# DeltaNet chunk inverse: 64 by 64 diagonal blocks in quarters of the TensorE array, both chunks in one PSUM bank

**Profile.** The page is one execution under the profiler, slowest core; times in us unless marked ns, Lnnn a source line. Parts: engine busy times, 40 slices in busy tenths (PEclk is TensorE's granted clock), DMA queues, the critical chain, the costliest instruction groups (busy, mean ns, idle before and its releaser), DMA issues.

```text
span 1667.1 us, 27902 instructions; the slowest of 8 cores (1651.8 to 1667.1 us)
## 1 busy us (share of the span) xinstructions
PE 1461.1 (88%) x11414; PEld 909.4 (55%) x11414; DVE 821.5 (49%) x1327; ACT 721.4 (43%) x1400; POOL 546.9 (33%) x582
## 2 busy tenths in 40 slices
PE   3577888888829878888889999999999999999996
PEld 2465777777617667676644444445444444444542
DVE  4566777777624777665632222237631432323421
ACT  2656666777735455666632222246311112112221
POOL 4333544545432433221213333356421212112102
PEclk9787999999969988898889999999999999999998
DMA  8472434444395534430481221024561442433311
GB/s 171 108 126 47 71 58 71 71 58 71 62 191 128 146 84 126 100 64 17 73 175 26 45 32 26 7 71 139 203 221 61 153 138 79 154 109 102 130 61 45
DMA packets 44912, 159.24 MB, mean 96 GB/s; under 512 B 6444, under 2 KB 7696, under 8 KB 43696
## 3 DMA queue, kind: packets, MB, share of 16 engines
q0 software_dynamic: 31328, 110.64, 31.7%
q1 hardware_dynamic: 13456, 46.82, 8.4%
HBM read 191.49 MB, written 36.36 MB: 137 GB/s over the span
## 4 chain that ended last, share of the span: by engine, by line
PE 70%; DVE 12%; ACT 9%; DMA 6%; issue 2%; POOL 1%; POOLq 0%; DVEq 0%; ACTq 0%; SPq 0%
PE psum L106 67%; PE psum L111 2%; ACT glnv L116 2%; ACT L116 2%; DMA wkv<-w_mem_kv 2%; DMA xt<-x_prompt 1%; DVE hS L121 1%; ACT mP L116 1%; DVE gVb L121 1%; DMA geGbc<-decay_h 1%; DVE hth L158 1%; ACT hln L116 1%; DVE gknT L121 1%; DVE gTn L138 1%; DVE gNT L121 1%
## 5 line engine op out<-in xcount | busy, mean ns | idle before, releaser
L106 PE MATMUL psum<-hnT,wfi 128*128 128x512 bf16 (+1 forms) x1760 | 315.8, 342 | 1.7 <-DVE hnT L121 0.9
L106 PEld LDWEIGHTS psum<-hnT,wfi 128*128 128x128 bf16 x1760 | 147.7, 98 | 167.9 <-DMA wfi<-w_ffn_in_h 2.6
L106 PE MATMUL psum<-xnT,wgate 128*128 128x512 bf16 (+1 forms) x960 | 190.8, 343 | 0.0
L116 ACT ACTIVATE fth<-psum 128x512 f32<-128x512 f32 x110 | 57.5, 523 | 234.0 <-PE psum L106 230.6
L116 ACT ACTIVATE mgth<-psum 128x512 f32<-128x512 f32 (+1 forms) x120 | 62.1, 522 | 196.2 <-DVE mgterm L133 116.5
L133 DVE SCALAR_TENSOR_TENSOR fs<-fth,psum 128x512 f32<-128x512 f32 x110 | 65.4, 594 | 142.3 <-ACT fth L116 141.5
L106 PEld LDWEIGHTS psum<-xnT,wgate 128*128 128x128 bf16 x960 | 82.9, 98 | 92.2 <-issue 1.8
L106 PE MATMUL psum<-wfoa,actT 128*128 128x512 bf16 (+1 forms) x578 | 130.3, 379 | 0.0
L101 POOL DMA_DIRECT2D wfi<-w_ffn_in_h x88 | 47.1, 535 | 233.3 <-PE psum L106 229.1
L133 DVE SCALAR_TENSOR_TENSOR mgterm<-mgth,psum 128x512 f32<-128x512 f32 (+1 forms) x80 | 47.5, 594 | 110.8 <-PE psum L106 94.8
L106 PE MATMUL psum<-xnT,whg 128*128 128x256 bf16 (+1 forms) x864 | 101.9, 278 | 0.0
(11 more groups left out here) (329 smaller groups left out, 2887.7 us busy)
## 6 DMA issues: line engine op xcount, KB each, us to landing
wfi<-w_ffn_in_h POOLq DMA_DIRECT2D x88, 512.0 KB, 3.7
w_ffn_in_h<-w_ffn_in POOLq DMA_DIRECT2D x22, 512.0 KB, 15.4
xt<-x_prompt SPq DMA_DIRECT2D x16, 512.0 KB, 5.7
oxt<-x_prompt SPq DMA_DIRECT2D x16, 512.0 KB, 3.7
y_prompt<-fyt SPq DMA_DIRECT2D x16, 512.0 KB, 2.6
wgate<-w_in_gates POOLq DMA_DIRECT2D x8, 768.0 KB, 6.9
w_ffn_out_h<-w_ffn_out POOLq DMA_DIRECT2D x22, 256.0 KB, 16.0
wfoa<-w_ffn_out_h POOLq DMA_DIRECT2D x17, 256.0 KB, 4.1
```

The costliest lines, as they stand in the source:

```text
L106: return self.go(self.h.matmul(out, lhsT=lhsT, rhs=rhs, start=start, stop=stop))
L116: return self.go(self.h.activation(out=out, in_=in_, func=func, **kw))
```

**Old kernel.**

| what | value |
|---|---|
| time, median of 3 runs | 1663.55 us (1663.01 to 1663.6) |
| profiled execution, slowest core's span | 1667.1 us (cores 1651.8 to 1667.1) |
| its busy time: TensorE, VectorE, ScalarE, GpSimd | 1461.1, 821.5, 721.4, 546.9 us |
| pattern of one window, repeated in the trace | 44.35 us (264.00 to 308.35 us) |
| busy in it: TensorE, VectorE, ScalarE | 39.93, 32.43, 31.49 us; granted clock 0.92 |
| eight 128x128 matmuls of 128 columns in that pattern | 0.45 us from first start to the next group's start (286.66 to 287.11 us) |
| stream L in 132 us of it (V, T and P products) | 432 matmuls of 128 columns; 36 mask operations of V, 679 ns each; 15 copies of T on VectorE, 681 ns each; 15 of T and 36 of P on ScalarE, about 600 ns each |
| longest waits of TensorE, 116 to 578 us | for `gVb` on VectorE 26.6 us in all, for the DMA of `whg` 16.3 us, for `gPT` on ScalarE 7.8 us |

**Reference program.**

```python
def step(S, inp):                     # gdn_chunked
    qc, kc, vc, bc, gc = inp
    G = jnp.cumsum(gc, axis=-1)
    L = jnp.exp(jnp.where(tri, G[..., :, None] - G[..., None, :], -jnp.inf))
    kb = kc * bc[..., None]
    M = jnp.where(strict, jnp.einsum('bhtd,bhsd->bhts', kb, kc) * L, 0.0)
    rhs = jnp.concatenate([vc * bc[..., None], kb * jnp.exp(G)[..., None]], axis=-1)
    X = lax.linalg.triangular_solve(eye + M, rhs, left_side=True, lower=True,
                                    unit_diagonal=True)
    u, w = X[..., :GDN_DV], X[..., GDN_DV:]
    v_new = u - jnp.einsum('bhtd,bhdv->bhtv', w, S)
    ...
```

**Modification.** The matrices are inverted as two diagonal blocks of 64 by 64, and the off-diagonal block comes last. Each 128-column product becomes two products of a 64 by 64 weight block with 64 columns, one on partitions 0 to 63 and one on 64 to 127. The diagonal rounds are five in place of six, and a sixth round has one V product and one P product of the off-diagonal block for each head. Both chunks share one PSUM bank per product, so one operation of 128 x 512 evicts what two did. In a prompt window the matmuls of L go from 144 of 128 columns to 272 of 64 columns. T is copied by ScalarE alone; the last P of the diagonal blocks is copied by VectorE in two halves. The stream has 13 steps in place of 19, the last at 61.6 in place of 62.6; the period in `GTIMES` stays 66.0, and the lags of L on all engines become empty. The masks shrink to 64 by 64, and `PTF` becomes one tile for both chunks, whose unused block is set to zero once.

```diff
-    for k in range(7):
+    for k in range(6):
         m = ((t >> (k + 1)) == (u >> (k + 1))) & ((t >> k) != (u >> k)) & (t > u)
-        ms.append(m.astype(np.float32) + np.eye(128, dtype=np.float32))
+        ms.append(m.astype(np.float32) + np.eye(64, dtype=np.float32))
     ms.append(ms[0].T.copy())
-    return np.concatenate(ms, axis=1).astype(ml_dtypes.bfloat16)
+    m = np.concatenate(ms, axis=1)
+    return np.concatenate([m, m], axis=0).astype(ml_dtypes.bfloat16)
...
     "period": 66.0,
-    "L": (-0.1, 6.5, 11.9, 12.0, 16.2, 19.1, 20.0, 30.3, 32.2, 33.1, 37.3, 41.3, 42.9, 48.5, 51.4, 55.6, 57.0, 58.2, 62.6),
+    "L": (-0.1, 6.5, 11.9, 16.2, 20.0, 30.3, 33.1, 37.3, 42.9, 48.5, 53.4, 57.0, 61.6),
...
-    Tn = [[A.new("gTn%d_%d" % (i, c), [128, 4, 128], BF16) for c in range(2)] for i in range(2)]
-    PTb = [[A.new("gPT%d_%d" % (i, c), [128, 4, 128], BF16) for c in range(2)] for i in range(2)]
-    Vb = [A.new("gVb%d" % c, [128, 4, 128], BF16) for c in range(2)]
+    Tn = [A.new("gTn%d" % i, [128, 2, 4, 64], BF16) for i in range(2)]
+    PTb = [A.new("gPT%d" % i, [128, 2, 4, 64], BF16) for i in range(2)]
+    Vb = A.new("gVb", [128, 2, 4, 64], BF16)
...
-    NT = [[A.new("gNT%d_%d" % (i, c), [128, 4, 128], BF16) for c in range(2)] for i in range(2)]
+    NT = [A.new("gNT%d" % i, [128, 2, 4, 128], BF16) for i in range(2)]
...
         elif name in ("T", "P"):
-            at = ("dve" if name == "T" and rest[1] == 1 else "act", "L", 2 + 3 * (rest[0] - 1) + rest[1])
+            at = ("dve" if name == "P" and rest[0] == 5 else "act", "L", 2 * rest[0])
         elif name == "V":
-            at = ("dve", "L", 1 + 3 * (rest[0] - 1))
+            at = ("dve", "L", 2 * rest[0] - 1)
...
             N = NT[j % 2]
+            halves = (0,) if is_s else (0, 64)
+            hp = lambda t, c, h, r: t[r:r + 64, c, h, :]
+            hd = lambda t, c, h, r: t[r:r + 64, c, h, r:r + 64]
+
+            def blocks(ps, lhsT, rhs):
+                for c in cs:
+                    for h in range(4):
+                        for r in halves:
+                            m = e.mm(ps[r:r + 64, c * 256 + h * 64:c * 256 + h * 64 + 64], lhsT(c, h, r), rhs(c, h, r))
+                return m
+
+            bank(g_dve, "T0", j)
             for c in cs:
-                bank(g_dve, "T0", j, c)
                 e.wait_ge(g_pool, "NTI", j, c)
                 for h in range(4):
-                    m = e.tr(PSB[gbk["T0", j, c]][0:TT, h * 128:h * 128 + TT], N[c][0:TT, h, 0:TT], idt)
-                m.then_inc(*g_pe.up("I", j, c))
-            yield
-            for k in range(1, K):
+                    for r in halves:
+                        m = e.tr(PSB[gbk["T0", j]][r:r + 64, c * 256 + h * 64:c * 256 + h * 64 + 64], hd(N, c, h, r), ident_bf[r:r + 64, r:r + 64])
+            m.then_inc(*g_pe.up("I", j))
+            yield
+            for k in range(1, 2 if is_s else 6):
                 cur = (k - 1) % 2
-                for c in cs:
-                    ps = bank(g_dve, "V", j, k, c)
-                    if k == 1:
-                        e.wait_ge(g_dve, "T0", j, c)
-                    else:
-                        e.wait_ge(g_act, "P", j, k - 1, c)
-                        if c == 1:
-                            e.wait_ge(g_dve, "T", j, k - 1, c)
-                    for h in range(4):
-                        m = e.mm(ps[0:TT, h * 128:h * 128 + TT], N[c][0:TT, h, 0:TT], Tn[cur][c][0:TT, h, 0:TT])
-                    m.then_inc(*g_pe.up("V", j, k, c))
+                ps = bank(g_dve, "V", j, k)
+                if k == 1:
+                    e.wait_ge(g_dve, "T0", j)
+                else:
+                    e.wait_ge(g_act, "T", j, k - 1)
+                blocks(ps, lambda c, h, r: hd(N, c, h, r), lambda c, h, r: hp(Tn[cur], c, h, r)).then_inc(*g_pe.up("V", j, k))
                 yield
-                for c in cs:
-                    e.wait_ge(g_dve, "V", j, k, c)
-                    if k < K - 1:
-                        ps = bank(g_dve if c == 1 else g_act, "T", j, k, c)
-                        for h in range(4):
-                            m = e.mm(ps[0:TT, h * 128:h * 128 + TT], PTb[cur][c][0:TT, h, 0:TT], Vb[c][0:TT, h, 0:TT])
-                        m.then_inc(*g_pe.up("T", j, k, c))
-                    ps = bank(g_act, "P", j, k, c)
-                    for h in range(4):
-                        m = e.mm(ps[0:TT, h * 128:h * 128 + TT], Vb[c][0:TT, h, 0:TT], PTb[cur][c][0:TT, h, 0:TT])
-                    m.then_inc(*g_pe.up("P", j, k, c))
-                    yield
+                e.wait_ge(g_dve, "V", j, k)
+                if not is_s:
+                    ps = bank(g_act, "T", j, k)
+                    if k > 1:
+                        e.wait_ge(g_act, "P", j, k - 1)
+                    blocks(ps, lambda c, h, r: hp(PTb[cur], c, h, r), lambda c, h, r: hp(Vb, c, h, r)).then_inc(*g_pe.up("T", j, k))
+                ps = bank(g_dve if k == 5 else g_act, "P", j, k)
+                blocks(ps, lambda c, h, r: hp(Vb, c, h, r), lambda c, h, r: hp(PTb[cur], c, h, r)).then_inc(*g_pe.up("P", j, k))
+                yield
+            if is_s:
+                return
+            ps = bank(g_dve, "V", j, 6)
+            e.wait_ge(g_act, "T", j, 5)
+            for c in cs:
+                for h in range(4):
+                    m = e.mm(ps[64:128, c * 256 + h * 64:c * 256 + h * 64 + 64], N[0:64, c, h, 64:128], Tn[1][0:64, c, h, :])
+            m.then_inc(*g_pe.up("V", j, 6))
+            yield
+            ps = bank(g_act, "P", j, 6)
+            e.wait_ge(g_dve, "V", j, 6)
+            for c in cs:
+                for h in range(4):
+                    m = e.mm(ps[0:64, c * 256 + h * 64:c * 256 + h * 64 + 64], Vb[64:128, c, h, :], PTF[64:128, c, h, 64:128])
+            m.then_inc(*g_pe.up("P", j, 6))
+            yield
...
-                    m = e.mm(ps[:, h * 128:h * 128 + TT], kbg[g][c][0:TT, h, :], PTF[c][0:TT, h, 0:TT])
+                    m = e.mm(ps[:, h * 128:h * 128 + TT], kbg[g][c][0:TT, h, :], PTF[0:TT, c, h, 0:TT])
...
         def st_l(j):
             (tok0, W, TT, cs, is_s) = GW[j]
-            K = 2 if is_s else 7
-            yield
-            for k in range(1, K):
-                nxt = k % 2
+            yield
+            if is_s:
                 yield
-                for c in cs:
-                    if k < K - 1 and c == 0:
-                        e.wait_ge(g_pe, "T", j, k, c)
-                        e.act(Tn[nxt][c][0:TT, :, 0:TT], heads(PS[gbk["T", j, k, c]], TT, TT), AF.Copy).then_inc(*g_act.up("T", j, k, c))
-                    e.wait_ge(g_pe, "P", j, k, c)
-                    if k < K - 1:
-                        dst = PTb[nxt][c]
-                    else:
-                        dst = PTF[c]
-                        if j > 0:
-                            e.wait_ge(g_pe, "u", j - 1, c)
-                    e.act(dst[0:TT, :, 0:TT], heads(PS[gbk["P", j, k, c]], TT, TT), AF.Copy).then_inc(*g_act.up("P", j, k, c))
-                    yield
+                e.wait_ge(g_pe, "P", j, 1)
+                e.wait_ge(g_pe, "u", j - 1, 1)
+                e.act(PTF[0:64, 0, :, 0:64], PS[gbk["P", j, 1]][0:64, 0:256].rearrange("p (h t) -> p h t", h=4), AF.Copy).then_inc(*g_act.up("P", j, 1))
+                yield
+                return
+            for k in range(1, 6):
+                yield
+                e.wait_ge(g_pe, "T", j, k)
+                if k == 1 and j > 0:
+                    e.wait_ge(g_pe, "P", j - 1, 6)
+                e.act(Tn[k % 2][:, :, :, :].rearrange("p c h t -> p (c h t)"), PS[gbk["T", j, k]][:, :], AF.Copy).then_inc(*g_act.up("T", j, k))
+                if k < 5:
+                    e.wait_ge(g_pe, "P", j, k)
+                    e.act(PTb[k % 2][:, :, :, :].rearrange("p c h t -> p (c h t)"), PS[gbk["P", j, k]][:, :], AF.Copy).then_inc(*g_act.up("P", j, k))
+                yield
+            yield
+            e.wait_ge(g_pe, "P", j, 6)
+            e.act(PTF[0:64, :, :, 64:128].rearrange("p c h t -> p (c h) t"), PS[gbk["P", j, 6]][0:64, :].rearrange("p (a t) -> p a t", a=8), AF.Copy).then_inc(*g_act.up("P", j, 6))
+            yield
...
         def st_l(j):
             (tok0, W, TT, cs, is_s) = GW[j]
-            K = 2 if is_s else 7
-            lm = lambda k: AP(lmk, k * 128, [[8 * 128, TT], [0, 4], [1, TT]])
+            N = NT[j % 2]
+            n = len(cs)
+            halves = (0,) if is_s else (0, 64)
+            rows = 64 * len(halves)
+
+            def lm(k, r0, r1):
+                m = lmk[r0:r1, k, :]
+                return AP(m.tensor, m.offset, [list(m.ap[0]), [0, 4 * n], [1, 64]])
+
+            flat = lambda t, r0, r1: t[r0:r1, 0:n, :, :].rearrange("p c h t -> p (c h) t")
+            pt = lambda ps, r0, r1: ps[r0:r1, 0:256 * n].rearrange("p (a t) -> p a t", a=4 * n)
             e.wait_ge(k_lmk, "lmk")
-            for c in cs:
-                e.wait_ge(g_pool, "NTI", j, c)
-                if j > 0:
```

(95 more changed lines are left out.)

**Forecast.** The prediction had a VectorE and ScalarE chain, then TensorE, bound each window; -1.5 us per pattern gave -12 us over eight, plus about -2 us in the drain: 1650 us, range 1632 to 1670 us.

**Outcome.** Change in run time: -0.3%.

The changed kernel takes 1659.93 us in the median of 20 runs (1657.56 us the fastest), against 1663.67 us in 20 runs of the kernel before. The ratio is 0.997, with a 95% interval of 0.996 to 0.9981: faster by 0.3%, where 0.8% was forecast. In 4 of the 20 runs of the changed kernel a part of the cores ran at a lower granted clock and the time was 1868 to 1882 us; every ratio in this document compares only runs without this, so it is not the quotient of the medians. In the profiled execution the slowest core's span is 1657.4 us, and the cores lie between 1644.8 and 1657.4 us.

The account below looks back on a forecast made before the run.

Parts of the forecast that it names:

- The gain of one window: Each repeating 44.35 us pattern of a prompt window: terms sum to -2.4 us, taken as -1.5 us for new waits.
- The part bound by the chain of VectorE and ScalarE: First 20.7 us of the pattern: fewer V masks, T copies and L evictions on the chain, 2.1 us less.
- The part bound by TensorE: Second 23.6 us of the pattern: 56 matmuls of L become 112; between 0.7 us more and 1.2 less, put at 0.3 less.
- A change of form: Change of block size between TensorE matmul groups: 0.2 us, read from four 64 by 64 matmuls occupying 0.36 us.
- The drain of the last window: After the last prompt window, where L alone sets the pace: about 2 us less.
- eight patterns give -12 us: Over the eight prompt windows: the -1.5 us per pattern comes in all eight, -12 us in sum.
- The rival named in the forecast: Prompt windows: quarters do not overlap, 13 groups cost 0.2 us each; 11 us more, 1675 us; chance of slower 0.21.

**Why the prediction had the direction right and the size wrong.**

The forecast was 1650 us, 13.7 us less than before, and the kernel gained about 5 us (ratio 0.997, 0.996 to 0.9981). The main cause of the measured outcome is this: a DeltaNet window became 1.6 us shorter, 44.35 to 42.8 us, by fewer evictions on VectorE and ScalarE and shorter products on TensorE, but TensorE's instructions came late on six of the eight cores. TensorE stood idle for up to 7.6 us (3.0 us in the mean of the cores, 0.4 us at most before), and the time is that of the slowest core. With the weight conversions of each window issued as three separate pairs, clear of the short transfers of the decay rows, the idle time fell to 0.8 us at most, and the changed kernel took 0.9913 (0.9894 to 0.9933) of the kernel before. The kernel before gained 0.0023 by the same edit. So the best estimate of what late instructions cost is 0.34%, 5.7 of the 8.7 us that were missing. The intervals of the ratios leave it between about 0.1 and 0.6%.

- **The gain of one window, 1.5 us after a cut from 2.4 us, was right in size, in part by luck.** Undisturbed windows measured 1.6 us. The cut was made for new waits in the in-order lists, and what used it up was new work on the chain.
- **The part bound by the chain of VectorE and ScalarE was mis-sized.** I said 2.1 us less; it was 1.3 us (20.7 to 19.4 us). More left the chain than I said, 3.5 us: two copies of T (1.21 us), both V masks (1.21 us), one P copy of ScalarE (0.48 us, where I said 0.3 us; ScalarE loses 7 of the 17 evictions of the inverse per window, not a third) and a group of products of 0.62 us. But I overlooked what the change puts there instead, 2.09 us: the last P of the diagonal blocks, 0.68 and 0.70 us on VectorE, and the V eviction of the new sixth round, 0.71 us. A copy over 64 partitions costs as much as one over 128, 688 against 681 ns.
- **The part bound by TensorE was right.** I said 0.3 us less, and it was 0.4 us. The quarters do overlap: sixteen products of 64 by 64 took 0.28 us, 18 ns each, where eight products of 128 by 64 had taken 34 ns each. Eight products in one quarter alone took 0.37 us up to the next group of full form, as long as sixteen on alternate quarters. A change of form costs about 0.08 us a group of sixteen, not the 0.2 us that I read from a group of only four in the sample window; what else lies in the 0.36 us of that group is open. The Trainium skill, TensorEngine Tiling (Array Packing), Key Properties, says that tiles load weights and multiply in parallel and that a change of mode drains the array. The trace's 18 ns agree with the first, and its 0.08 us with the second.
- **The drain of the last window was wrong in sign, and small.** I said 2 us less. From the last input projection of the DeltaNet to the first matmul of the next branch it took 31.3 us before and 33.8 us after (means of the cores). With the conversions in three pairs in both kernels it was 31.7 and 33.4 us. With the bursts, a shorter wait for the load of `whg` behind it took the loss up: 15.8 us before and 11.2 us after, and 50 us into the next branch the cores were ahead by about 10 us in the mean.
- **The step that failed is "eight patterns give -12 us".** It let the slowest core run the short window eight times. With the conversions in three pairs in both kernels, so that hardly any instruction came late, this held: the cores reached the last input projection of the DeltaNet 12.6 us earlier by the change (423.8 and 411.3 us, means). With the bursts left as they were, they came 8.8 us earlier in the mean, and the last of them only 6.3 us (430.1 and 423.8 us). At the first matmul of the next branch the last core was 5.1 us ahead. Lateness strikes single windows of single cores, and the metric takes the worst core: the cores with no gap above 0.2 us reached the next branch 7.8 and 14.2 us earlier than before, and the two with the most idle time at the same time as before. (These are single executions. The slowest spans of the two profiled, 1667.1 and 1657.4 us, lie 9.7 us apart, as that of the kernel before was above its median.)
- **The rival named in the forecast, 1675 us by quarters that do not overlap, is refuted** by the 18 ns.
- **A lower clock is not the cause.** The granted clock fell from 0.935 to 0.928 (means of the cores), but it is 0.927 in the faster kernel with three pairs as well, and the work behind the DeltaNet took 1200.6 us before and 1197.6 us after.

How the lateness arises can be read in the records. For every 256 instructions of TensorE a transfer of 16,384 bytes comes in. It starts at the earliest when TensorE is at instruction 146 past the multiple of 256, and TensorE stops at 443 if it has not landed. So it may come late by the time that some 300 instructions take. A round of the inverse (V, T and P of both chunks) was 48 instructions in 1.3 us of TensorE's time and is now 96 in 1.0 us. Behind six conversions issued in 3 us the blocks that led to gaps started 7 to 11 us late. The kernel before had blocks as late as that, but there the allowance mostly lasted. It is the number of instructions that counts and not the length of the window: with every eviction of V, T and P in the diagonal rounds but the last P done twice, the windows were longer than before the change, 45.9 us, and TensorE still stood idle for want of instructions, 3.4 us in the mean of the cores and 9.5 us on one. The Trainium skill, Runtime: NRT & Kernel Launch, Instruction fetch mechanics, says that instructions come in blocks of 16 KiB, 256 each, by DMA, and calls the cost mostly hidden. The sizes agree, but here it was not hidden. The Trainium skill, DMA: Bandwidth & Descriptors, Queues, rings and completion order, says that each DMA engine takes turns between its queues a whole packet at a time. Packets of the conversions took up to 5.6 us in these records, so two of them ahead of a block would be enough for such a delay; that this turn-taking is the mechanism was not tested.

A gap costs time only where it lies on the chain that sets the window's length. One of 3.35 us on core 6 lies on it, ahead of products of the recurrence and the projection of the gates, and made its window 4.8 us longer (47.64 us). One of 2.13 us on the same core came just behind that projection, while the chain ran through ScalarE, and left its window at 42.96 us.

Two trials missed and bound the claim. With the conversions of the changed kernel in three pairs of which one stood right before the decay rows, the gaps were gone and the time did not move (1658.48 us), since a small transfer then took 6.3 us in place of 1.6 us to land. The same edit made the kernel before 1% slower. So an edit of the conversions need not be worth the same in both kernels, and the 5.7 us rest on its being so where the pairs stood clear of the decay rows. And with bursts of twelve conversions the kernel before became 1.7% slower by the decay rows, with hardly any instruction gap, though single blocks started up to 22 us late: held up by other waits, TensorE was at most at instruction 286 of the 443 when these landed. With the evictions done twice and the matmuls unchanged, undisturbed windows went from 42.8 to 45.9 us and the kernel took 1.0114 of the kernel before. This shows that evictions alone can set a window's length; how the gain of 1.6 us is shared between fewer evictions and shorter products, only the two parts tell, 1.3 us in the part bound by the chain and 0.4 us in the part bound by TensorE.

With the conversions in three pairs in both kernels the change is worth 0.64% (0.9936), 10.7 us of the 13.7 us forecast, and the means of the cores tell where the rest is: 12.6 us gained up to the last input projection, 1.8 us of them given back in the drain, 10.8 us at the next branch and 11.0 us at the end. So what is missing there is mostly the drain, +1.8 us where I said -2. What stays open is how much each single gap cost the slowest core.

**What to carry to other kernels.**

When a change doubles the number of instructions of an engine in less time, look at its instruction transfers too: "issue" gaps in the middle of a group, on some cores only, are their sign, and what stands in the DMA queues just before them is the place to act. Issue bulk transfers in small groups and away from short transfers that the chain waits for; in the kernel before, the same six conversions in three pairs cost 1% at one place and gained 0.2% at another. And for a metric of the slowest core, forecast how the cores will spread, not only the mean.

**What the runs showed of the hardware that was not expected.**

- Products on alternate quarters of 64 by 64 ran at 18 ns each at full clock, with 0.08 us more for a group before a full-form one. Eight in one quarter alone took as long as sixteen, 0.37 us.
- TensorE's instruction blocks of 16,384 bytes started 6.8 to 11.2 us late, behind bulk DMAs, where the changed kernel had a gap. Once TensorE had worked through about 300 instructions after the earliest start of a block, it stood still, for up to 3.8 us in one of the runs, until 0.9 to 1.5 us after the block had landed.
- A half-height eviction (64 x 512 from PSUM) took 688 ns on VectorE, a full one (128 x 512) 681 ns.
- After a gap of 2.16 us the next 16 matmuls of 256 columns took 3.55 us instead of 1.91 us, at a granted clock of 0.53 (the lower level), so this gap cost more than its length: the window with it was 3.0 us longer than an undisturbed one. A gap of 2.13 us that did not lie on the chain of waits cost nothing.
